# mLSTM heads with queries on the partitions: numerator and denominator from one product, norm by columns, results transposed back

## The edit

The numerator is now made with the queries on the partitions, in three tiles of 128, 128 and 4 queries: the weighted scores and queries become the stationary operands, and the values with their column of ones (129 columns) the moving ones. The denominator is column 128 of the same product. Its reciprocal is taken on VectorE for one value per query, the sums of squares come from ScalarE's squares by their accumulated output, and VectorE scales each row by one factor. Three transposes per head on TensorE turn the result back; VectorE multiplies it by gain and gate in one instruction. The floors of the denominators come from three transposes (step `floors`) in place of the third broadcast row; the copies of the normaliser states to 128 columns are gone. Steps `nrm` and `mix` are new, and the order of the steps around the heads is another.

```diff
@@ -204,6 +204,8 @@
 Y_POOL = (0, 1)
 Y_ORDER = (2, 0, 4, 6)
 KEEP_WARM = 5
+VA_STEP = 132
+Q_DEN, Q_SQUARES, Q_RS, Q_FACTOR = range(4)
 def normed(o):
@@ -250,12 +252,10 @@
     plan += [("qs", 4), ("bc_split", 0)] + [("qs", n) for n in range(5, 8)]
     t = T_OWN
-    plan += [("cols", SET_OWN), ("bc", 0), ("v", t), ("bc", 1), ("upd", t - 1), ("C", SET_OWN - 1), ("vt", t), ("k", t), ("kw", t), ("bc", 2)]
+    plan += [("cols", SET_OWN), ("floors", 0), ("bc", 0), ("v", t), ("bc", 1), ("upd", t - 1), ("C", SET_OWN - 1), ("vt", t), ("k", t), ("kw", t), ("bc", 2)]
     plan += split("group", GROUP_OM) + [("v", t + 1), ("bc", 3), ("upd", t), ("vt", t + 1), ("kT", 1)] + split("group", GROUP_OM + 1)
     plan += [("k", t + 1), ("kw", t + 1), ("qs", 8), ("kT", 2), ("upd", t + 1), ("C", SET_OWN), ("hi", 0)]
-    plan += [("qs", 9), ("hi", 1), ("S", 0), ("qs", 10), ("hi", 2), ("S", 1), ("num", 0), ("qs", 11), ("hi", 3), ("S", 2), ("head", 0), ("num", 1)]
-    plan += [("S", 3), ("hi", 4), ("num", 2), ("head", 1), ("early", 0), ("early", 1), ("head", 2), ("num", 3), ("early", 2), ("early", 3)]
-    plan += [("head", 3), ("hi", 5)]
+    plan += [("qs", 9), ("hi", 1), ("S", 0), ("qs", 10), ("hi", 2), ("S", 1), ("num", 0), ("qs", 11), ("hi", 3), ("S", 2), ("nrm", 0), ("num", 1), ("S", 3), ("num", 2), ("head", 0), ("hi", 4), ("nrm", 1), ("mix", 0), ("early", 0), ("num", 3), ("head", 1), ("nrm", 2), ("mix", 1), ("early", 1), ("head", 2), ("nrm", 3), ("mix", 2), ("early", 2), ("head", 3), ("mix", 3), ("early", 3), ("hi", 5)]
     plan += [("lo", n) for n in range(POOL_SLABS)]
     split_slabs = POOL_SLABS
@@ -319,6 +319,7 @@
     k_bank, v_bank, gate_bank, small_bank, work = bank[0], bank[1], bank[4], bank[5], (bank[6], bank[7])
     ms_ps, cols_ps, oT_ps = small_bank[:, 0:MT], small_bank[:, 264:292], small_bank[:, 384:512]
     rs_cols_ps = small_bank[:, 296:312]
+    floors_ps = small_bank[:, 316:328].rearrange("p (j h) -> p j h", j=3)
     area = Place(nc, KV_AREA, GROUP_AREA)
...
@@ -347,7 +348,10 @@
     decay = area("decay", [P, HEADS, KEYS + P])
     causal = area("causal", [P, KEYS])
     area = Place(nc, X_AREA + 3 * KC * MT * 4, MIX_AREA)
-    qw, floor = area("q_weighted", [P, HEADS, MT]), area("floor", [P, HEADS, MT])
+    qw = area("q_weighted", [P, HEADS, MT])
+    by_query = [area(f"by_query{n}", [P, 3, P]) for n in (0, 1)]
+    floors = area("floors", [P, 3, HEADS])
+    stats = [area(f"stats{n}", [P, 4, 3]) for n in (0, 1)]
     area = Place(nc, MIX_AREA, ATT_AREA)
     mix_hi = [area("mixm_hi", [P, HEADS, MT], F32R)]
...
@@ -476,7 +482,12 @@
     def v_bank_of(t):
         return work[1] if t == 1 else v_bank
-    num_bank, den_bank = [gate_bank, acc_bank[0], work[0], gate_bank], [small_bank, acc_bank[1], work[1], small_bank]
+    num_bank, turned_bank = [gate_bank, acc_bank[0], work[0], gate_bank], [small_bank, acc_bank[1], work[1], small_bank]
+
+    def by_query_ps(h):
+        return num_bank[h][:, 0:3 * VA_STEP].rearrange("p (j v) -> p j v", j=3)
+
+    query_tiles = [(slice(0, P), P), (slice(P, OWN), P), (slice(OWN, MT), DECQ)]
     qs_bank = [v_bank, work[0], k_bank, v_bank] + [work[0], work[1]] * 2 + [work[0], v_bank, work[0], work[1]]
     def sums_upto(i):
@@ -691,7 +702,8 @@
         sp.wait_ge(C_sb, SET_OWN + 1)
         sp.dma_start(o["c_out"], C_fin[:]).then_inc(state_out, 16)
         sp.dma_start(o["m_out"], m_keep[:, SETS:SETS + 1]).then_inc(state_out, 16)
-        sp.wait_ge(num_v, 3 * HEADS)
+        sp.wait_ge(num_ps, HEADS)
+        sp.wait_ge(head_turned, HEADS)
         sp.dma_start(p_raw[:], a["p_main"]).then_inc(p_in, 16)
         for s in range(RING, SLABS):
             load_slab(s)
@@ -920,33 +932,32 @@
                 act.wait_ge(row_bc_v, 5)
                 act.wait_ge(row_bc_a, 4)
                 act.wait_ge(ms_done, X_AGAIN)
-                act.activation(bc_hi[:], bc_rows[:], ACT.Copy)
+                act.activation(bc_hi[:], bc_rows[:, 0:2, :], ACT.Copy)
                 act.activation(sel_r[:], sel[:], ACT.Copy).then_inc(bc_hi_made, 1)
             elif step == "bc":
                 h = n
                 g_own, g_dec = cols[SET_OWN % 2], cols_dec
                 act.wait_ge(cols_sb, SET_OWN + 1)
                 act.wait_ge(bc_ps, h + 1)
-                act.activation(floor[:, h, :], gate_bank[:, 0:MT], ACT.Copy).then_inc(bc_a, 1)
                 act.wait_ge(bc_v, 4 * h + 3)
                 act.activation(decay[:, h, 0:KEYS], decay[:, h, 0:KEYS], ACT.Exp, bias=g_own[:, 8 + h:9 + h])
                 act.activation(decay[:, h, KEYS:], decay[:, h, KEYS:], ACT.Exp, bias=g_own[:, 20 + h:21 + h])
                 act.activation(decay_dec[:, h, :], decay_dec[:, h, :], ACT.Exp, bias=g_dec[0:DEC, 8 + h:9 + h]).then_inc(bc_a, 1)
             elif step == "num":
-                hd = h_den[n % 2][:]
-                act.wait_ge(num_v, 3 * n + 2)
-                act.activation(hd, hd, ACT.Ln).then_inc(den_inv, 1)
-                act.wait_ge(den_inv, 2 * n + 1)
-                act.activation(hd, hd, ACT.Exp, scale=-1.0).then_inc(den_inv, 1)
-                act.wait_ge(num_v, 3 * n + 3)
-                act.activation(hd, h_num[n % 2][:], ACT.Square, scale=DK ** -0.5).then_inc(h_squared, 1)
+                h, st, ps = n, stats[n % 2], by_query_ps(n)
+                act.wait_ge(num_v, 3 * h + 3)
+                for j, (_, r) in enumerate(query_tiles):
+                    if h >= 1:
+                        act.wait_ge(h_squared, 3 * (h - 1) + j + 1)
+                    if h >= 2:
+                        act.wait_ge(head_v, 3 * (h - 2) + 1)
+                    act.activation(squares[0:r, j, :], ps[0:r, j, 0:DK], ACT.Square, scale=st[0:r, Q_DEN, j:j + 1], accum_out=st[0:r, Q_SQUARES, j:j + 1]).then_inc(h_squared, 1)
+                act.wait_ge(h_squared, 3 * h + 3)
+                act.activation(st[:, Q_RS, :], st[:, Q_SQUARES, :], ACT.Ln, scale=1.0 / DK, bias=eps[:]).then_inc(head_rs, 1)
+                act.wait_ge(head_rs, 2 * h + 1)
+                act.activation(st[:, Q_RS, :], st[:, Q_RS, :], ACT.Exp, scale=-0.5).then_inc(head_rs, 1)
             elif step == "head":
-                act.wait_ge(head_ms, n + 1)
-                hd = h_den[n % 2][:]
-                act.activation(hd, num_bank[n][:, 0:MT], ACT.Ln, bias=eps[:]).then_inc(head_rs, 1)
-                act.wait_ge(head_rs, 2 * n + 1)
-                act.activation(hd, hd, ACT.Exp, scale=-0.5).then_inc(head_rs, 1)
-                act.wait_ge(head_v, 2 * n + 2)
+                act.wait_ge(head_gated, n + 1)
                 act.activation(mix_hi[0][:, n, :], h_num[n % 2][:], ACT.Copy).then_inc(mix_hi_made, 1)
             elif step == "hi":
                 act.wait_ge(slab_in[n % RING], 16 * (n // RING + 1))
@@ -1216,9 +1227,7 @@
                     pe.wait_ge(row_v, SET_OWN * ROW_V + 2)
                     pe.wait_ge(qs_sb, 7)
                 pe.wait_ge(bc_v, 4 * h)
-                if h >= 1:
-                    pe.wait_ge(bc_a, 2 * h - 1)
-                for r, out in ((0, work[0]), (2, gate_bank), (1, work[1])):
+                for r, out in ((0, work[0]), (1, work[1])):
                     if h == 0 and r == 1:
                         pe.wait_ge(qs_sb, 8)
                     pe.matmul(out[:, 0:MT], sel_r[:, h, :], bc_hi[:, r, :], start=True, stop=False)
@@ -1235,36 +1244,52 @@
                 pe.matmul(out[:, 0:KEYS], kT_own[:, h, 0:P], q_m[:, h, 0:OWN], start=True, stop=True)
                 pe.matmul(out[:, KEYS:KEYS + P], kT_own[:, h, P:OWN], q_m[:, h, P:OWN], start=True, stop=True)
                 pe.matmul(out[0:DEC, KEYS + P:KEYS + P + DECQ], kT_decm[:, h, :], q_m[:, h, OWN:MT], start=True, stop=True).then_inc(hS_ps, 1)
+            elif step == "floors":
+                pe.wait_ge(row_bc_a, 4)
+                small_bank_read()
+                in_small_bank[floors_sb] = 0
+                for j, (queries, r) in enumerate(query_tiles):
+                    ins = pe.transpose(floors_ps[0:r, j, :], bc_rows[:, 2, queries], ident[0:HEADS, 0:HEADS])
+                ins.then_inc(floors_ps_made, 1)
             elif step == "num":
-                h, w = n, weighted[n % 2]
-                num, den = num_bank[h], den_bank[h]
+                h, w, ps = n, weighted[n % 2], by_query_ps(n)
                 pe.wait_ge(hS_sb, 2 * h + 2)
-                pe.wait_ge(n_made, 2)
+                pe.wait_ge(bc_v, 4 * h + 4)
+                pe.wait_ge(own_ones, 1)
+                if h == 0:
+                    pe.wait_ge(C_sb, SET_OWN)
+                    pe.wait_ge(row_v, SET_OWN * ROW_V + 2)
+                if h == 1:
+
+                    pe.wait_ge(C_sb, SET_OWN + 1)
+                if h == 2:
+
+                    pe.wait_ge(qs_sb, 11)
+                if h == 3:
+
+                    pe.wait_ge(head_v, 3)
+                first, second, state = v_own[0][:, h, :], v_own[1][:, h, :], C[:, h, :]
+                products = ((0, w[:, 0:P], first), (0, qw[:, h, 0:P], state),
```

(119 more changed lines are left out.)

## The program it belongs to

```python
s = jnp.einsum('bhtd,bhsd->bhts', qb, kb) * jnp.exp(dmat - mt[..., None])
num = jnp.einsum('bhts,bhsv->bhtv', s, vb) + w_inter[..., None] * jnp.einsum('bhtd,bhdv->bhtv', qb, c)
den = jnp.sum(s, axis=-1) + w_inter * jnp.einsum('bhtd,bhd->bht', qb, n)
h = num / jnp.maximum(jnp.abs(den), jnp.exp(-mt))[..., None]
...
h_m = jax.nn.sigmoid(o_m) * _rmsnorm(h_til, g_head.reshape(MLSTM_HEADS, V_DIM)).reshape(B, S, MLSTM_WIDTH)
...
x = x + jnp.concatenate([h_m, o_a], axis=-1) @ w_out
```

## Where the time went without the edit

| What | us |
| --- | --- |
| median of 3 runs | 598.8 |
| runs, from and to | 598.04 to 619.38 |
| the profiled execution, its own time | 599.32 |
| span of its slowest core, shown by the profile | 597.5 |
| spans of the eight cores | 591.8 to 597.5 |
| TensorE matmul busy in that span | 580.5 (97%) |
| VectorE busy | 368.0 (62%) |
| ScalarE busy | 281.0 (47%) |
| share of TensorE in the chain that ended last | 92% |

### One profiled run, no edit

The page is one execution under the profiler, slowest core; times in us unless marked ns, Lnnn a source line. Parts: engine busy times, 40 slices in busy tenths (PEclk is TensorE's granted clock), DMA queues, the critical chain, the costliest instruction groups (busy, mean ns, idle before and its releaser), DMA issues.

```text
span 597.5 us, 10170 instructions; the slowest of 8 cores (591.8 to 597.5 us)
## 1 busy us (share of the span) xinstructions
PE 580.5 (97%) x3975; PEld 519.4 (87%) x3975; DVE 368.0 (62%) x728; ACT 281.0 (47%) x539; POOL 109.1 (18%) x115
## 2 busy tenths in 40 slices
PE   6999999999999999999999999999999999999994
PEld 4678987878787878789879899999999999999994
DVE  2567477675777676735353449599788454455464
ACT  3856554243544244312275457465555444343663
POOL 0302031312040203000003325222222000010013
PEclk9899998999999999999999999999999999999998
DMA  7950543020202020202207306365555555555501
GB/s 188 308 168 2 159 120 119 1 72 1 72 2 72 0 72 2 72 1 96 73 1 244 129 19 256 118 231 182 194 183 178 181 182 195 182 178 181 173 1 71
DMA packets 25703, 69.91 MB, mean 117 GB/s; under 512 B 3788, under 2 KB 10612, under 8 KB 24760
## 3 DMA queue, kind: packets, MB, share of 16 engines
q1 hardware_dynamic: 25656, 69.26, 34.6%
HBM read 67.49 MB, written 1.86 MB: 116 GB/s over the span
## 4 chain that ended last, share of the span: by engine, by line
PE 92%; DVE 4%; DMA 2%; ACT 1%; issue 1%; SPq 0%; DVEq 0%; ACTq 0%
PE bank L101 25%; PE bank L103 25%; PE bank L102 25%; PE state_sums L1137 3%; DMA kv_raw<-w_kv 2%; PE bank L1199 1%; PE bank L1052 1%; PE bank L1053 1%; PE bank L1037 1%; PE bank L1210 1%; PE bank L1013 1%; PE bank L1104 1%; PE state_sums L1065 1%; PE bank L1259 1%; DVE group_lo L1360 1%
## 5 line engine op out<-in xcount | busy, mean ns | idle before, releaser
L1601 DVE TENSOR_TENSOR slab_lo<-slab_raw,slab_hi 128x1024 fp32r<-128x1024 f32 x76 | 105.0, 1397 | 16.0 <-ACT slab_hi L953 15.9
L101 PE MATMUL bank<-kv_hi,x_hi 128*128 128x512 f32 x256 | 106.3, 415 | 0.7 <-DVE kv_lo L1360 0.7
L953 ACT ACTIVATE slab_hi<-slab_raw 128x1024 fp32r<-128x1024 f32 x82 | 85.4, 1055 | 43.4 <-DMA slab_raw<-slabs 43.3
L103 PE MATMUL bank<-kv_hi,x_lo 128*128 128x512 f32 x256 | 102.3, 400 | 0.0
L102 PE MATMUL bank<-kv_lo,x_hi 128*128 128x512 f32 x256 | 102.2, 399 | 0.0
L101 PE MATMUL bank<-h_hi,slab_hi 128*128 128x260 f32 x320 | 90.6, 283 | 0.0
L103 PE MATMUL bank<-h_hi,slab_lo 128*128 128x260 f32 x320 | 90.3, 282 | 0.0
L102 PE MATMUL bank<-h_lo,slab_hi 128*128 128x260 f32 x320 | 90.2, 282 | 0.0
L103 PE MATMUL bank<-u_hi,slab_lo 128*128 128x260 f32 x256 | 72.3, 283 | 0.0
L101 PE MATMUL bank<-u_hi,slab_hi 128*128 128x260 f32 x256 | 72.3, 282 | 0.0
L102 PE MATMUL bank<-u_lo,slab_hi 128*128 128x260 f32 x256 | 72.1, 282 | 0.0
(11 more groups left out here) (360 smaller groups left out, 1111.4 us busy)
## 6 DMA issues: line engine op xcount, KB each, us to landing
slab_raw<-slabs SPq DMA_DIRECT2D x82, 512.0 KB, 4.5
group_raw<-w_group SPq DMA_DIRECT2D x6, 1024.0 KB, 8.2
x_raw<-x_pre SPq DMA_DIRECT2D x12, 512.0 KB, 5.2
kv_raw<-w_kv SPq DMA_DIRECT2D x8, 512.0 KB, 11.5
x_raw_main<-x_main SPq DMA_DIRECT2D x2, 520.0 KB, 16.5
x_raw<-x_main SPq DMA_DIRECT2D x2, 520.0 KB, 3.9
x_now<-x_main SPq DMA_DIRECT2D x1, 1040.0 KB, 8.8
y<-x_now SPq DMA_DIRECT2D x4, 260.0 KB, 2.4
```

The costliest lines, as they stand in the source:

```text
L101: pe.matmul(out, w_hi, x_hi, start=first, stop=False)
L103: return pe.matmul(out, w_lo, x_hi, start=False, stop=last)
L953: act.activation(slab_hi[n % RING][:], slab_raw[n % RING][:], ACT.Copy).then_inc(slab_hi_made, 1)
L1601: dve.tensor_tensor(slab_lo[n % RING][:], slab_raw[n % RING][:], slab_hi[n % RING][:], ALU.subtract).then_inc(slab_lo_made, 1)
```

## Timing with the edit

Faster: a run takes 0.84% less time than it did.

The changed kernel takes 594.25 us (median; 592.82 to 594.57) against 599.19 us of the kernel before on the same chip: the ratio is 0.9916, with a 95% interval of 0.9901 to 0.9931, by which it is 5.0 us less. Some executions, such as one of 619.38 us of the kernel before, are slow, with cores at a lower granted clock than in the others; the ratios and all times of the experiments leave them out. The profiled execution took 593.35 us; its slowest core, core 2, has a span of 591.3 us.

A forecast was written before the change was run, and what follows sets the result against it. TensorE was taken to bound the kernel around the heads: 14.5 + 1.9 + 1.0 - 8.1 - 2.4 - 0.7 = 6.2 us saved, less about half a microsecond of waits, so 598.8 - 5.7 = about 593.1 us, range 590.0 to 597.0.

The forecast's parts named there:

- The cause it named: Among the heads: instructions taken from TensorE's queue shorten the kernel, 598.8 - 5.7 = about 593.1 us.
- Both products of the four heads: Heads, removed: each head's product runs twice, 3.66 us together, some 14.5 us for four heads.
- their single products: Heads, added: seven matmuls a head with 129 moving columns, 0.29 us each, 2.0 a head, 8.1 us in all.
- The matmuls with ones: Heads, removed: each head's matmul that summed the squares, 0.54 us, about 1.9 us in all.
- the transposes: Heads, added: three transposes a head, estimated at 0.6 us a head, 2.4 us in all.
- The broadcast steps: Broadcasts, removed: the third row, a third of 6.4 us of overlapping matmul time, say 1.0 us of the queue.
- The floors: Floors, added: their transposes, with a wait for the columns' copy that shares their bank, 0.7 us.
- The one wait of the heads: Last two heads: waits of about half a microsecond in all, from the longer path from product to transposes.
- the condition: TensorE's queue: removed instructions shorten the kernel as long as the new order leaves no wait in it.
- The way to the other side: Heads: VectorE's fixed order makes each head's transposes wait some 2.5 us, costing 10 us, ending at 603 us.

## Review

### Why the prediction was right: less work in TensorE's queue, in an order that covers the path

**The main cause.** The forecast was 593.1 us, 5.7 us less; the kernel took 594.25 us, 5.0 us less. The cause it named, work taken from TensorE's queue among the heads, is what the traces show: from the columns' transposes ahead of the broadcasts to the first matmul of the MLP, the slowest core needed 86.27 us before (285.29 to 371.56) and 80.42 us after (284.88 to 365.30), 5.85 us less, and behind that the two traces run alike (225.9 and 226.0 us to the end). With every head's products made twice, 7.7 us more of TensorE work made the stretch from the first head's product to the first matmul on the heads' results 7.1 us longer and the kernel, by its ratio to the kernel before, 6.8 us slower.

**The terms.** Both products of the four heads took 14.48 us before (forecast 14.5); their single products take 7.63 us (forecast 8.1). The matmuls with ones took 1.68 us (1.9), the transposes take 2.02 us (2.4). The broadcast steps are 0.96 us shorter (1.0). The floors cost 0.80 us, of which 0.43 us are their wait (0.7). The one wait of the heads is 0.80 us (0.5). That makes 14.48 + 1.68 + 0.96 - 7.63 - 2.02 - 0.80 - 0.80 = 5.87 us, beside the 5.85 read off directly. The single sizes missed by up to 0.5 us, some one way and some the other, and that they nearly cancel is luck. So is part of the price of the products: the forecast took 0.29 us a matmul from the length of a row of four, 1.16 us; from the row's start to the next (293.47 to 294.39 us) it is 0.23. The matmuls for the 4 sample queries, at 0.31 us each, made up about half of the difference.

**Where a step missed.** The prediction expected waits of half a microsecond in all for the last two heads, from the longer path. The only wait stands in front of the third head's transposes and has another cause, so that the size came near is luck: a VectorE product of 128x3 elements, both operands in SBUF, took 1.23 us in place of 0.15, until GpSimd's subtraction for a slab ended. With that subtraction moved the product took 0.15 us and the wait fell to 0.17.

And the prediction had no term for the clock: behind the floors' wait of 0.43 us, three of the eight cores ran at half the granted clock for some 3 us and lost 1.55 us. With the floors' transposes moved to where nothing makes them wait, no core lost it. The time is that of the slowest core, and in the traced execution of the change that core was not one of the three. With the subtraction moved, and with the products made twice, the slowest core was one that had lost the clock there, and it ended 0.4 and 0.6 us behind the last core that had kept it. So the clock may hold a part of the 0.7 us between the forecast and the measured gain; no run shows how much.

**The order decided whether the gain came.** The prediction named the condition, that the new order leaves no wait in TensorE, and gave it half a microsecond. The order is worth far more. The changed kernel with its steps in the old order took 599.8 us, no better than the kernel before. The stretch from the first head's product to the first matmul on the heads' results is 27.2 us in the kernel before and 21.7 us after; in the old order it took 24.0 us on seven cores, with waits of 1.48, 1.42 and 0.23 us ahead of three heads' transposes. On the slowest core it took 29.2 us, with half the granted clock behind the first wait, a second wait of 3.55 us, and half the clock again; that one core meets this in most executions is inferred from the mean granted clock of the slowest cores. From the other side, with the second product simply left out of the kernel before, 7.3 us went out of the queue and the time stayed at 598.0 us, a ratio of 0.9991, since 4.4 us of waits and a stretch at half the clock took their place. "TensorE is busy all the time" therefore did not mean that work taken out of it would be gained; in these runs the full gain came only with other TensorE work laid between a head's products and its transposes.

**The way to the other side** that the prediction named, about 2.5 us of wait per head and 603 us, did not come in this order; in the old order it came in part. What a good order without the new layout would bring stays open: the one tried made a wait of its own, 2.7 us for a bank that ScalarE still read, and took 604.4 us.

### What to carry to other kernels

Where an engine is busy all the time, ask of each piece of work to be removed what it covers: follow the path of the neighbours under it and count how much other work the order leaves in between, before the removed time is booked as gained. A short wait behind a row of tiny matmuls can cost more than itself, since the granted clock may fall behind it; put small steps where their operands have long been ready. Where the slowest core sets the time, look at all cores and not only at the slowest: here the half clock behind a wait made one core of eight the slowest in the trace of the old order, while in the trace of the change it hit three cores and not the slowest.

### What the runs showed of the hardware

A VectorE product with both operands in SBUF that began in the middle of a GpSimd subtraction lasted until that ended (341.90 to 343.13 us, GpSimd to 343.11), while the VectorE instruction just before it, with one operand in PSUM, took its usual 0.49 us beside the same subtraction. The kernel before shows it too: a 128x260 product of two operands in SBUF took 1.86 us beside a GpSimd subtraction (337.25 to 339.11 us, GpSimd 336.48 to 338.83), and 0.49 for the next head. The Trainium skill, "SBUF — State Buffer", section "Who interferes with whom", states that a VectorE instruction with two SBUF inputs contends with a GpSimd instruction that reads SBUF, and that what they share, a pair of ports, is "an exclusive lock"; this trace agrees, with 1.23 us for a product that took 0.15 alone.

TensorE's granted clock fell from 1.00 to 0.50, from 2.4 to 1.2 GHz, after an idle stretch of 3.56 us, on all eight cores, and 260-column matmuls then started 0.22 us apart in place of 0.12. The Trainium skill, "TensorE: Matmul & The Clock Gate", section "What's actually happening", puts it that "the default state is throttled, and activity releases the throttle"; the rows agree, at 0.50 behind the idle stretch and 1.00 again some 3 us of matmuls later.

It also fell on some cores, not on others, behind shorter idle stretches: behind 2.67 us on six of eight cores, behind 1.48 us on one of eight. Behind an idle stretch of only 0.43 us that followed eight matmuls of four columns each it fell on 10 of 32 cores, and 512-column matmuls then started 0.43 us apart in place of 0.24; behind one of 0.80 us between matmuls of 260 and 128 columns it fell on none of 16.
